# Two square-ReLU MLPs: first layer as seven Strassen block products per 512 outputs instead of four dense tiles

## The chip, the cores and the metric

The program runs on one core of a Trainium2 chip. The metric is device time in microseconds (us). The engines are TensorE (PE; its weight loads are listed as PEld), VectorE (DVE), ScalarE (ACT), GpSimd (POOL) and SyncE (SP), which sends transfers. Each engine runs its own instructions in order and waits on semaphores of the others.

## What is computed

The reference is two layers of one network and two of another, over 512 tokens of width 1024. The change concerns only the MLPs of the second network, one in each of its layers (named s0 and s1 in the kernel):

```python
D_MODEL = 1024
SEQ = 512
D_FF_2 = 4 * D_MODEL

def _sq_relu_mlp_2(h, w1, w2):
    return jnp.square(jax.nn.relu(h @ w1)) @ w2
...
        h_lat = h_lat + mod_l[5] * _sq_relu_mlp_2(
            _modulate(_rmsnorm(h_lat, norm2_g[i]), mod_l[3], mod_l[4]), mlp_w1[i], mlp_w2[i])
```

Everything is in float32. h is 512 x 1024, w1 1024 x 4096 and w2 4096 x 1024.

## The kernel before

**Precision.** Activations lie feature-major in SBUF: eight tiles of 128 features by 512 tokens. Each float32 factor is split into a high part, rounded to the type float32r, and a low part, the remainder. A product is three matmuls: high by high, low by high, high by low. The matmul is `pe_dense`; L732 are its two matmuls with the high activations, L736 the one with the low activations.

**Weight tiles.** A weight tile is 128 x 1024 (eight 128 x 128 blocks, 512 KB). SP's queue sends it to a ring of four slots (`raw`), ScalarE makes the high part (`act_split`, L482) in a ring of three (`whi`), VectorE the low part (`dve_split`, L489), which overwrites the raw tile (`wlo` is the same memory). All four engines follow one list, `tile_order`; at step i of it ScalarE and VectorE split the tile that is up to two places ahead.

**An MLP** (`second_mlp`, then `mlp`) has four rounds. A round makes 1024 of the 4096 hidden features, in eight fc1 tiles, and then adds their part to the outputs, in eight fc2 tiles. Every tile is 24 matmuls of 512 columns. An fc1 tile ends in one PSUM bank; ScalarE takes the ReLU (L1118), VectorE squares (L1142), ScalarE makes the high part (L1120), VectorE the low part (L1145). An fc2 tile is added to x by VectorE (L790, `dve_add_gated`).

**Jobs.** During s0 the next layer's modulation is computed by 48 VectorE instructions over a 128 x 1024 tile (L597), spread over the 64 steps of the MLP by `modulation`; s1 has none.

**Start of an MLP.** After the norm, `dve_second_h` scales a tile of x (L2260), ScalarE makes high part and full value (L2268, L2272), GpSimd the low part (L2279). The first two fc1 tiles run side by side, so that matmuls start with the first of the eight tiles of h.

## Time and profile before

| | |
|---|---|
| median of three runs | 3029.77 us (3029.25 to 3034.2) |
| span of the profiled execution | 3031.0 us |
| TensorE busy | 2885.6 us, 95% |
| VectorE, ScalarE, GpSimd busy | 1611.5, 1070.0, 335.6 us |
| matmul lines of the dense products, L732 and L736 | 42% of the chain that ended last |

The profiled execution's span is the time that it is compared by; it stands 1.2 us above the median of the runs. Busy time counts the compute instructions alone. The chain that ended last is followed back from the last instruction to whatever released each step. Since matmuls overlap, the record of one is longer than the distance to the next; a rate is read from the distance between starts, or from a stretch of many.

### The profile page before, as it was taken

To read this page: it belongs to the slowest core of one execution; us is meant where nothing else is said; L and a number is where in the kernel's file an instruction comes from. 1 tells how busy PE (TensorE), PEld (TensorE's weight loads), DVE (VectorE), ACT (ScalarE), POOL (GpSimd) and SP (SyncE) were. 2 spreads that over 40 slices of the span, in tenths; PEclk is the share of its full clock that TensorE was granted. 3 is DMA by queue.
4 is the path that set the end of the run, shared out by engine and by line. 5 is a ranking of instruction groups with operands and counts; after the bars stand their busy time and mean duration, and the time that the engine had idled before them with its cause. 6 is when DMAs were issued, how large, how long until landed. Compare 5 with 4: busy or idle time off the path is not lost.

```text
span 3031.0 us, 39732 instructions
## 1 busy us (share of the span) xinstructions
PE 2885.6 (95%) x16034; PEld 2261.3 (75%) x16034; DVE 1611.5 (53%) x2502; ACT 1070.0 (35%) x1791; POOL 335.6 (11%) x371
## 2 busy tenths in 40 slices
PE   7999999999999988999999998998899999899998
PEld 6766667888888856767677776776668887678886
DVE  3656544656566656754554446637635555344433
ACT  4245443312222242653432335213542233343222
POOL 2022211200000030321201002001410000110000
PEclk9999999999999999999999999999999999899999
DMA  7222001556565511001322322211025555123232
GB/s 279 81 101 71 15 15 42 188 195 209 170 211 183 172 55 42 15 8 49 103 90 91 104 91 70 94 56 56 20 94 176 169 174 167 65 83 96 92 97 77
DMA packets 88477, 315.73 MB, mean 104 GB/s; under 512 B 9991, under 2 KB 12295, under 8 KB 88040
## 3 DMA queue, kind: packets, MB, share of 16 engines
q1 hardware_dynamic: 59040, 213.94, 21.3%
q10 hardware_dynamic: 29256, 99.26, 9.9%
q8 instruction: 128, 2.10, 0.3%
q14 instruction: 53, 0.43, 0.0%
HBM read 311.06 MB, written 2.10 MB: 103 GB/s over the span
## 4 chain that ended last, share of the span: by engine, by line
PE 56%; DVE 3%; ACT 2%; issue 1%; POOL 1%; DVEq 0%; ACTq 0%; POOLq 0%
PE bank L732 28%; PE bank L736 14%; PE bank L1235 2%; PE bank L3033 1%; PE bank L1296 1%; PE bank L1252 1%; PE bank L1727 1%; PE bank L2122 1%; PE bank L1846 1%; PE bank L2810 1%; PE bank L842 1%; PE bank L3109 0%; PE bank L1244 0%; PE bank L3125 0%; ACT t L482 0%
## 5 line engine op out<-in xcount | busy, mean ns | idle before, releaser
L732 PE MATMUL bank<-t 128*128 128x512 f32 x6368 | 1737.3, 373 | 22.8 <-ACT t L1038 7.6
L732 PEld LDWEIGHTS bank<-t 128*128 128x128 f32 x6368 | 1102.2, 189 | 275.0 <-issue 48.5
L736 PE MATMUL bank<-t 128*128 128x512 f32 x3184 | 1057.5, 370 | 6.6 <-POOL t L1047 6.5
L736 PEld LDWEIGHTS bank<-t 128*128 128x128 f32 x3184 | 550.7, 189 | 125.1 <-POOL t L1047 11.3
L482 ACT ACTIVATE t<-t 128x1024 fp32r<-128x1024 f32 x350 | 367.3, 1053 | 698.7 <-PE bank L736 455.0
L489 DVE TENSOR_TENSOR t<-t 128x1024 fp32r<-128x1024 f32 x350 | 430.8, 1234 | 317.9 <-ACT t L482 316.1
L790 DVE SCALAR_TENSOR_TENSOR t<-bank,t 128x512 f32<-128x512 f32 x192 | 129.8, 694 | 351.3 <-PE bank L736 334.4
L597 DVE SCALAR_TENSOR_TENSOR t<-t 128x1024 f32<-128x1024 f32 x176 | 210.3, 1223 | 2.8 <-DMA t<-in_mod 2.7
L1142 DVE TENSOR_TENSOR t<-t 128x512 f32<-128x512 f32 (+1 forms) x128 | 98.7, 771 | 177.9 <-ACT t L1118 177.9
L1436 POOL TENSOR_SCALAR t<-t 128x768 f32<-128x768 f32 (+3 forms) x160 | 125.7, 789 | 524.4 <-DVE t L1404 524.3
L1118 ACT ACTIVATE t<-bank 128x512 f32<-128x512 f32 (+1 forms) x128 | 83.1, 649 | 242.5 <-PE bank L736 241.1
L1235 PE MATMUL bank<-t 64*128 64x384 f32 (+2 forms) x768 | 137.0, 475 | 16.3 <-ACT t L1334 5.1
L1145 DVE TENSOR_TENSOR t<-t 128x512 fp32r<-128x512 f32 (+1 forms) x128 | 97.7, 763 | 96.2 <-ACT t L1120 96.2
L1379 DVE TENSOR_REDUCE t<-bank 128x1 f32<-128x768 f32 (+1 forms) x120 | 96.7, 846 | 88.8 <-PE bank L1244 67.3
L1324 ACT ACTIVATE t<-bank 128x384 f32<-128x384 f32 (+1 forms) x160 | 73.6, 460 | 174.3 <-PE bank L1252 173.9
L1120 ACT ACTIVATE t<-t 128x512 fp32r<-128x512 f32 (+1 forms) x128 | 87.8, 686 | 124.5 <-DVE t L1142 124.5
L858 ACT ACTIVATE t<-t 128x512 f32<-128x512 f32 (+1 forms) x64 | 43.8, 684 | 248.6 <-DVE t L790 182.8
L1252 PE MATMUL bank<-t 128*128 128x128 f32 x784 | 121.8, 284 | 9.5 <-DVE t L1390 6.7
L1252 PEld LDWEIGHTS bank<-t 128*128 128x128 f32 x784 | 86.8, 142 | 58.9 <-issue 30.7
L1334 ACT ACTIVATE t<-bank,t 128x768 f32<-128x768 f32 (+3 forms) x160 | 124.1, 780 | 14.0 <-DVE t L1379 8.0
L1296 PE MATMUL bank<-t 128*64 128x128 f32 x1568 | 104.9, 281 | 2.0 <-DVE t L1410 2.0
L1235 PEld LDWEIGHTS bank<-t 64*128 64x128 f32 x768 | 67.5, 189 | 52.3 <-issue 22.9
(317 smaller groups left out, 2263.2 us busy)
## 6 DMA issues: line engine op xcount, KB each, us to landing
t<-in_mod ACTq DMA_DIRECT2D x176, 512.0 KB, 3.9
t<-in_l0fc SPq DMA_DIRECT2D x64, 512.0 KB, 4.2
t<-in_l1fc SPq DMA_DIRECT2D x64, 512.0 KB, 3.4
t<-in_s0fc SPq DMA_DIRECT2D x64, 512.0 KB, 4.1
t<-in_s1fc SPq DMA_DIRECT2D x64, 512.0 KB, 3.4
t<-in_mod SPq DMA_DIRECT2D x48, 512.0 KB, 4.5
t<-in_mixin SPq DMA_DIRECT2D x24, 512.0 KB, 3.4
t<-in_l0in SPq DMA_DIRECT2D x12, 512.0 KB, 3.5
```

The lines of the kernel that those rows point to most:

```text
L482: act.activation(whi[:, a % NS, :], raw[:, a % NR, :], ACT.Copy).then_inc(*up("act_whi", a))
L489: dve.tensor_tensor(wlo[:, a % NR, :], raw[:, a % NR, :], whi[:, a % NS, :].bitcast(F32), ALU.subtract).then_inc(*up("dve_wlo", a))
L597: dve.scalar_tensor_tensor(x, x, 1.0, sil[:, :], ALU.mult, ALU.mult, accum_out=modt[L][:, j, s:s + 1]).then_inc(*up("dve_job", (name, n)))
L732: pe.matmul(acc.ap[:, o:o + m], w[:, ws], Hh[:, k, o:o + m], start=k == 0 and w is hi, stop=False)
L736: ins = pe.matmul(acc.ap[:, o:o + m], hi[:, ws], Hl[:, k, o:o + m], start=False, stop=k == NK - 1)
L790: ins = dve.scalar_tensor_tensor(x[:, o:o + n], acc.ap[:, o:o + n], mcol(L, part, k, s), x[:, o:o + n], ALU.mult, ALU.add)
L1142: dve.tensor_tensor(r2[m % 2][:, 0:n], a, a, ALU.mult).then_inc(*up("dve_asq", (name, e)))
L1235: ins = pe.matmul(places[side][:, 512 * r + o:512 * r + o + m], g["q"][side](c), g["k"][side][:, k0:k0 + m], start=r not in begun, stop=last)
L1252: ins = pe.transpose(turns[r].ap[:, P * b:P * b + P], p[:, P * i:P * i + P], mat("ident"))
L1296: ins = pe.matmul(b6.ap[64 * side:64 * side + 64, 0:P], g["v"][side](kb), PT[(2 * u + side) % 3][:, r, b, :], start=i == 0, stop=i == len( ...
L1334: act.activation(keys_of(p, g), scores_of(ps[side], g), ACT.Exp, bias=row[:, 7:8], accum_out=row[:, 3:4]).then_inc(*ps[side].freed((tag, u ...
L1436: pool.tensor_scalar(x, x, stat(u, side)[:, 7:8], 1.0, ALU.mult, ALU.mult).then_inc(*up("pool_prob", (tag, u, side)))
```

## The change

In s0 and s1 the fc1 product is no longer made tile by tile. Four output tiles (512 hidden features) make a **quad**: outputs, contraction and tokens are each halved, and the 2 x 2 block product is made by seven block products P0 to P6 (Strassen's scheme in Winograd's form) instead of eight. A round has two quads, called A and B below, and then its eight fc2 tiles, which stay as they were.

- **TensorE**: a block product is 24 matmuls of 256 columns, each with a 128 x 128 weight block; a quad is 168 of them, where four tiles were 96 of 512 columns. It ends in one PSUM bank (`fours`, taken in the order 0, 1, 2, 3, 0, 1, 2).
- **Weight blocks**: a quad loads four blocks (places 0, 4, 5, 3 of its seven) and makes four sums and differences of them: k1 = k4 + k5, k2 = k1 - k0, k4 = k0 - k4, k6 = k3 - k2. The first two are made by VectorE; k4 and k6 by GpSimd, but in quad 0 by VectorE. All seven are split into high and low parts. Since the low part overwrites the raw block, the split of block 0 waits for k2 and for k4 (`dve_split`).
- **Token blocks**: of h, seven operands (quarters of h and differences of them) are made once at the start of the MLP: four differences, two by VectorE and two by GpSimd (`difference`), and each split into a high part by ScalarE (`high`) and a low part by VectorE (`low`).
- **Results**: ScalarE copies P0 and P1 from PSUM to SBUF, VectorE adds P2 and P4 to earlier ones (`partial`), GpSimd makes two more sums in SBUF (`corner_parts`), VectorE finishes the four corners of the quad (`corner_sum`: an addition out of PSUM for three of them and a square-ReLU in one instruction for each); high and low parts follow (`corner_high`, `corner_low`).
- **Rings**: from the mixer's output projection on, nine weight slots instead of four and four high slots instead of three, in memory that the mixer has released. SP's transfers follow the new slots.

The core of the diff:

```diff
+    def quad(self, name, Q):
+        keys = [(name, Q, p) for p in range(7)]
+        self.start[len(self.keys)] = (name, Q)
+        for p, key in enumerate(keys):
+            self.use(key)
+            self.phase[key] = p
+        for p in (0, 4, 5, 1, 3, 2, 6):
+            self.alloc.append(keys[p])
+            if p in BLOCKS:
+                self.block[keys[p]] = 4 * Q + BLOCKS.index(p)
...
+BLOCKS = (0, 4, 5, 3)
+NR, NS, NM, NE = 4, 3, 3, 14
+XR, XS = 5, 1
...
+def quad_order(t, name):
+    for q in range(4):
+        t.quad(name + "fc1", 2 * q)
+        t.quad(name + "fc1", 2 * q + 1)
+        for m in range(NK):
+            t.tile((name + "fc2", 8 * q + m))
+    t.mark((name, "end"))
...
+    def sum_engine(key):
+        return "pool" if key[2] in (4, 6) and key[1] else "dve"
...
+    def block_sum(eng, Q, name, key, a, b, op):
+        wait_slot(Q, key)
+        for x in (a, b):
+            Q.wait_ge(*(landed_at(x) if x in seq.block else sum_at(x)))
+        eng.tensor_tensor(landed_of(key), landed_of(a), landed_of(b), op).then_inc(*up(f"{name}_sum", key))
+    def block_sum3(eng, Q, name, k):
+        Q.wait_ge(*sum_at(k[1]))
+        for x in (k[0], k[4]):
+            Q.wait_ge(*landed_at(x))
+        eng.tensor_tensor(landed_of(k[4]), landed_of(k[0]), landed_of(k[4]), ALU.subtract).then_inc(*up(f"{name}_sum", k[4]))
...
     def dve_split(a):
-        DVEQ.wait_ge(*at(f"tile_in{a % NR}", a))
+        key = seq.keys[a]
+        if seq.phase.get(key) == 2 and sum_engine(quad_keys(a - 2)[6]) == "dve":
+            k = quad_keys(a - 2)
+            block_sum(dve, DVEQ, "dve", k[6], k[3], k[2], ALU.subtract)
+        DVEQ.wait_ge(*block_at(key))
         DVEQ.wait_ge(*at("act_whi", a))
-        dve.tensor_tensor(wlo[:, a % NR, :], raw[:, a % NR, :], whi[:, a % NS, :].bitcast(F32),
-                          ALU.subtract).then_inc(*up("dve_wlo", a))
+        if key in seq.phase:
+            k = quad_keys(a - seq.phase[key])
+            for x in {0: (k[2], k[4]), 1: (k[2],), 2: (k[6],), 3: (k[6],), 5: (k[1],)}.get(seq.phase[key], ()):
+                DVEQ.wait_ge(*sum_at(x))
+        dve.tensor_tensor(low_of(key), landed_of(key), high_of(key).bitcast(F32), ALU.subtract).then_inc(*up("dve_wlo", a))
         seq.come["lo"] = a + 1
+        if a + 2 in seq.start:
+            k = quad_keys(a + 2)
+            block_sum(dve, DVEQ, "dve", k[1], k[4], k[5], ALU.add)
+        if a + 1 in seq.start:
+            k = quad_keys(a + 1)
+            block_sum(dve, DVEQ, "dve", k[2], k[1], k[0], ALU.subtract)
+            if sum_engine(k[4]) == "dve":
+                block_sum3(dve, DVEQ, "dve", k)
...
     def second_mlp(L, N, after, columns, jobs=None):
+        name = f"s{L - 2}"
+        keys = [fc2(name, 3, m) for m in range(NK)]
         with ExitStack() as S:
-            Hh, Hl = sb(S, [P, NK, NT], F32R), sb(S, [P, NK, NT], F32R)
-            with ExitStack() as s:
-                work = [sb(s, [P, NT]) for _ in range(5)]
+            Th = sb(S, [P, 7, 4, 256], F32R)
+            with ExitStack() as here:
+                F = sb(here, [P, 8, 4, 256])
+            Tl = sb(S, [P, 8, 4, 256], F32R)
+            with ExitStack() as here:
+                work = [sb(here, [P, NT]) for _ in range(6)]
+            Ah, Al = sb(S, [P, NK, NT], F32R), sb(S, [P, NK, NT], F32R)
+            cells = [sb(S, [P, NT]) for _ in range(4)]
+            M = Norm(after, LAT, [sb(S, [P, NT]) for _ in range(4)], False, updated_at(keys, after, False))
+            steps = [None] * 3
+            pool_all = None
+            if jobs:
+                *steps, pool_all = modulation(name, sb(S, [P, 1024]), jobs, 2, 62)
             begin_stage()
             pe_picks(N)
             pe_spread(N)
-            act_norm_end(N)
-            act_second_h(N, L, 2, work, Hh, range(NK))
-            dve_norm_end(N)
-            dve_second_h(N, work, range(NK))
-            pool_second_h(N, work, Hh, Hl)
-            return mlp(L, f"s{L - 2}", N.tag, LAT, Hh, Hl, after, False, columns, jobs=jobs)
+            pe_quads(name, Th, Tl, Ah, Al, M, keys, steps[0])
+            act_quads(L, N, name, F, Th, work, Ah, cells, M, steps[1])
+            dve_quads(L, N, name, F, Th, Tl, work, Ah, Al, cells, M, columns, steps[2])
+            pool_quads(name, F, cells)
+            if jobs:
+                pool_all()
+        return M
...
+    def pe_quads(name, Th, Tl, Ah, Al, M, keys, step):
+        def phase(Q, p):
+            key, bank = quad(name, Q, p), fours[QUAD_BANKS[p]]
+            pe_tiles(key)
+            i, hi, lo = pe_weights(key)
+            PEQ.wait_ge(*bank.claim(key))
+            PEQ.wait_ge(*at("act_thi", (name, p)))
+            for pair in range(2):
+                for k in range(4):
+                    ws = slice(512 * pair + P * k, 512 * pair + P * k + P)
+                    for w in (hi, lo):
+                        pe.matmul(bank.ap[:, 256 * pair:256 * pair + 256], w[:, ws], Th[:, p, k, :],
+                                  start=pair == 0 and k == 0 and w is hi, stop=False)
+            PEQ.wait_ge(*at("dve_tlo", (name, p)))
+            for pair in range(2):
+                for k in range(4):
+                    ws = slice(512 * pair + P * k, 512 * pair + P * k + P)
+                    ins = pe.matmul(bank.ap[:, 256 * pair:256 * pair + 256], hi[:, ws], Tl[:, p, k, :], start=False,
+                                    stop=pair == 1 and k == 3)
+            ins.then_inc(*up("pe_tile", i))
...
+        def copy(Q, p):
+            c = {0: 0, 1: 3}[p]
+            key, bank = quad(name, Q, p), fours[QUAD_BANKS[p]]
+            ACTQ.wait_ge(*made(key))
+            if Q:
+                ACTQ.wait_ge(*at("dve_alo", (name, Q - 1, c)))
+            act.activation(cells[c][:, :], bank.ap, ACT.Copy).then_inc(*bank.freed(key, "act"))
...
+        def partial(Q, p):
+            key, bank = quad(name, Q, p), fours[QUAD_BANKS[p]]
+            c, before = {2: (1, 0), 4: (2, 2)}[p]
+            source = cells[{2: 0, 4: 1}[p]]
+            if Q:
+                DVEQ.wait_ge(*at("dve_alo", (name, Q - 1, c)))
+            DVEQ.wait_ge(*product_read(name, Q, before))
+            DVEQ.wait_ge(*made(key))
+            dve.tensor_tensor(cells[c][:, :], bank.ap, source[:, :], ALU.add).then_inc(*bank.freed(key, "dve"))
+        def corner_sum(Q, c):
+            x = cells[c][:, :]
+            if c == 3:
+                DVEQ.wait_ge(*at("pool_corner", (name, Q)))
+            else:
+                p = {0: 3, 2: 5, 1: 6}[c]
+                key, bank = quad(name, Q, p), fours[QUAD_BANKS[p]]
+                DVEQ.wait_ge(*(product_read(name, Q, 2) if c == 0 else
+                               at({1: "pool_part", 2: "pool_corner"}[c], (name, Q))))
+                DVEQ.wait_ge(*made(key))
+                dve.tensor_tensor(x, bank.ap, x, ALU.add).then_inc(*bank.freed(key, "dve"))
+                DVEQ.wait_ge(*bank.after(key))
+            dve.scalar_tensor_tensor(x, x, 0.0, x, ALU.max, ALU.mult).then_inc(*up("dve_a", (name, Q, c)))
...
+        dve_norm_end(N)
+        for k in range(6):
+            y_of(k)
+        difference(1, 7, 0)
+        y_of(6)
+        y_of(7)
+        low(0)
+        difference(2, 6, 1)
+        low(1)
+        for q in range(4):
+            for Q in (2 * q, 2 * q + 1):
+                for p in range(7):
+                    corners = {4: (0,), 6: (2, 3)}.get(p, (1,) if p == 0 and Q % 2 else ())
+                    own = Q - 1 if p == 0 else Q
+                    if p in (3, 5):
+                        partial(Q, p - 1)
+                    for c in corners:
+                        corner_sum(own, c)
+                    if Q == 0 and p < 5:
+                        low(p + 2)
+                    dve_tiles(quad(name, Q, p))
+                    for c in corners:
+                        corner_low(own, c)
+                    if step and p % 2 == 0:
+                        step(16 * q + 4 * (Q % 2) + p // 2)
...
+    def pool_quads(name, F, cells):
+        def difference(p, a, b):
+            for x in (a, b):
+                POOLQ.wait_ge(*(operand_made(name, x) if x < 7 else at("act_h", (name, 3))))
+            pool.tensor_tensor(F[:, p, :, :], F[:, a, :, :], F[:, b, :, :], ALU.subtract).then_inc(*up("pool_t", (name, p)))
+        def corner_parts(Q):
+            POOLQ.wait_ge(*product_read(name, Q, 1))
+            POOLQ.wait_ge(*product_read(name, Q, 4))
+            pool.tensor_tensor(cells[1][:, :], cells[1][:, :], cells[3][:, :], ALU.add).then_inc(*up("pool_part", (name, Q)))
+            POOLQ.wait_ge(*at("pool_part", (name, Q)))
+            pool.tensor_tensor(cells[3][:, :], cells[2][:, :], cells[3][:, :], ALU.add).then_inc(*up("pool_corner", (name, Q)))
+        difference(5, 3, 2)
+        difference(4, 6, 7)
+        for Q in range(8):
+            corner_parts(Q)
+            if Q < 7:
+                k = [quad(name, Q + 1, p) for p in range(7)]
+                block_sum3(pool, POOLQ, "pool", k)
+                block_sum(pool, POOLQ, "pool", k[6], k[3], k[2], ALU.subtract)
```

**VectorE, in a round of s1.** Before, while fc1 tiles run, each tile has a square, a low part and one weight split (L489). Word for word, with what each row waits for:

```order
L790 SCALAR_TENSOR_TENSOR t<-bank,t 128x512 [waits s_pe_tile]
L489 TENSOR_TENSOR t<-t 128x1024 [waits s_act_whi,s_tile_in0]
L1142 TENSOR_TENSOR t<-t 128x512 [waits s_dve_alo,s_ps1_read]
L1145 TENSOR_TENSOR t<-t 128x512 [waits s_dve_asq,s_act_ahi]
L489 TENSOR_TENSOR t<-t 128x1024 [waits s_act_whi,s_tile_in1]
L1142 TENSOR_TENSOR t<-t 128x512 [waits s_dve_alo,s_ps0_read]
L1145 TENSOR_TENSOR t<-t 128x512 [waits s_dve_asq,s_act_ahi]
L489 TENSOR_TENSOR t<-t 128x1024 [waits s_act_whi,s_tile_in2]
```

Now, from product P3 of quad A on: L2609 is `partial`, L611 the split of a weight block, L587 a sum of blocks (`block_sum`), L2621 and L2623 `corner_sum`, L2628 `corner_low`.

```order
L2609 TENSOR_TENSOR t<-bank,t 128x512 [waits s_pe_tile,s_four0_read,s_dve_alo]
L611 TENSOR_TENSOR t<-t 128x1024 [waits s_act_whi]
L587 TENSOR_TENSOR t<-t 128x1024 [waits s_tile_in4,s_tile_in5]
L2621 TENSOR_TENSOR t<-bank,t 128x512 [waits s_pe_tile,s_four2_read]
L2623 SCALAR_TENSOR_TENSOR t<-t 128x512 [waits s_four3_read]
L611 TENSOR_TENSOR t<-t 128x1024 [waits s_act_whi]
L587 TENSOR_TENSOR t<-t 128x1024 [waits s_tile_in7,s_dve_sum]
L2628 TENSOR_TENSOR t<-t 128x2x256 [waits s_dve_a,s_act_ahi]
L2609 TENSOR_TENSOR t<-bank,t 128x512 [waits s_pe_tile]
L611 TENSOR_TENSOR t<-t 128x1024 [waits s_pool_sum,s_dve_sum,s_act_whi]
L2621 TENSOR_TENSOR t<-bank,t 128x512 [waits s_pe_tile,s_pool_corner]
L2623 SCALAR_TENSOR_TENSOR t<-t 128x512 [waits s_four1_read]
```

The split that waits for s_pool_sum is that of block 0 of quad B; it stands between the reading of P4 of quad A (the L2609 ahead of it) and the corners of P5.

**GpSimd, over a whole MLP.** Before, it has eight low parts of h at the MLP's start (L2279) and nothing until the next MLP, but for a few small sums of the modulation:

```order
L2279 TENSOR_TENSOR t<-t 128x512 [waits s_pool_y,s_act_hhi,s_ps0_read,s_act_h,s_act_square,s_pe_sum]
L2279 TENSOR_TENSOR t<-t 128x512 [waits s_act_h,s_act_hhi] x7
L611 TENSOR_TENSOR t<-t 128x48 [waits s_dve_job,s_ps2_read,s_pe_spread]
L615 TENSOR_SCALAR t<-t 128x8 [waits s_pool_own]
L615 TENSOR_SCALAR t<-t 128x8
```

Now, from the start of s1: L2678 is `difference`, L2684 and L2686 are `corner_parts` of quad 0, L594 is k4 (`block_sum3`) and L587 k6 of the quad that follows. These last four rows then repeat for each quad.

```order
L2678 TENSOR_TENSOR t<-t 128x1024 [waits s_pool_hlo,s_act_h,s_dve_columns,s_dve_t,s_act_square,s_pe_sum]
L2678 TENSOR_TENSOR t<-t 128x1024
L2684 TENSOR_TENSOR t<-t 128x512 [waits s_four0_read,s_four1_read]
L2686 TENSOR_TENSOR t<-t 128x512 [waits s_pool_part]
L594 TENSOR_TENSOR t<-t 128x1024 [waits s_tile_in8,s_tile_in0,s_dve_sum]
L587 TENSOR_TENSOR t<-t 128x1024 [waits s_dve_sum,s_tile_in6,s_pe_tile]
```

GpSimd makes k4 of quad B behind the two rows of `corner_parts` of quad A, and `corner_parts` waits for the reads of P1 and P4 (s_four1_read, s_four0_read).

## Rows read from the trace of the kernel before

**Rows 1.** The page's head and section 1 (busy us, share of span, count).

```profile
span 3031.0 us, 39732 instructions
PE 2885.6 (95%) x16034; PEld 2261.3 (75%) x16034; DVE 1611.5 (53%) x2502; ACT 1070.0 (35%) x1791; POOL 335.6 (11%) x371
```

**Rows 2.** Busy time by stretch: us, each engine's busy time and count, granted clock.

```profile
2280.00:2325.00 45.00, 45.00 (x195) 36.21 (x194) 25.94 (x35) 11.17 (x12) 0.00 (x0) 1.00 0.56 179
...
2795.90:2885.50 89.60, 89.60 (x385) 72.11 (x384) 36.70 (x40) 25.90 (x32) 0.00 (x0) 1.00 0.29 94
```

**Rows 3.** Waits, 2653 to 3021 us: total us, times, longest.

```profile
ACT t L482 <- PE bank L736: 103.5, 24, 4.5
```

**Rows 4.** Timeline, VectorE: read of the first fc2 tile of a round (start, us).

```profile
2290.87 0.75 DVE L790 SCALAR_TENSOR_TENSOR t<-bank,t 128x512 f32<-128x512 f32 x1
...
2706.31 0.75 DVE L790 SCALAR_TENSOR_TENSOR t<-bank,t 128x512 f32<-128x512 f32 x1 [1.34 <-PE bank L736]
...
2795.91 0.75 DVE L790 SCALAR_TENSOR_TENSOR t<-bank,t 128x512 f32<-128x512 f32 x1 [1.34 <-PE bank L736]
```

**Rows 5.** Chain that ended last, three stretches of 256-column matmuls (start, us, what).

```profile
1187.21 8.56 PE bank L1846 x72
...
2614.35 8.11 PE bank L3109 x48
...
2625.59 2.82 PE bank L3109 x24
```

**Rows 6.** Groups by shape, VectorE and ScalarE: count, busy us, mean ns, idle before.

```profile
L489 DVE TENSOR_TENSOR t<-t 128x1024 fp32r<-128x1024 f32 x350 | 430.8, 1234 | 317.9 <-ACT t L482 316.1
...
L597 DVE SCALAR_TENSOR_TENSOR t<-t 128x1024 f32<-128x1024 f32 x176 | 210.3, 1223 | 2.8 <-DMA t<-in_mod 2.7
...
L1710 DVE TENSOR_TENSOR t<-bank,t 128x512 f32<-128x512 f32 x22 | 15.0, 684 | 22.7 <-PE bank L1705 22.2
...
L2748 DVE SCALAR_TENSOR_TENSOR t<-t 128x512 f32<-128x512 f32 x12 | 9.0, 752 | 0.4
...
L482 ACT ACTIVATE t<-t 128x1024 fp32r<-128x1024 f32 x350 | 367.3, 1053 | 698.7 <-PE bank L736 455.0 <-DVE t L597 187.2 <-PE bank L1727 25.2
...
L1120 ACT ACTIVATE t<-t 128x512 fp32r<-128x512 f32 x96 | 60.7, 632 | 87.9 <-DVE t L1142 87.9
```

**Rows 7.** Groups by shape, GpSimd.

```profile
L2704 POOL TENSOR_TENSOR t<-t 128x256 fp32r<-128x256 f32 x8 | 5.9, 734 | 0.7
...
L2279 POOL TENSOR_TENSOR t<-t 128x512 fp32r<-128x512 f32 x24 | 31.0, 1290 | 110.7 <-ACT t L2272 108.2
...
L1047 POOL TENSOR_TENSOR t<-t 128x768 fp32r<-128x768 f32 x16 | 29.4, 1839 | 131.7 <-ACT t L1038 131.7
```

**Rows 8.** Timeline, two places where GpSimd and VectorE run together.

```profile
1097.14 1.84 POOL L1047 TENSOR_TENSOR t<-t 128x768 fp32r<-128x768 f32 x1 [0.28 <-ACT t L1038]
1098.27 1.79 DVE L489 TENSOR_TENSOR t<-t 128x1024 fp32r<-128x1024 f32 x1 [8.30 <-ACT t L482]
...
1548.28 1.22 DVE L489 TENSOR_TENSOR t<-t 128x1024 fp32r<-128x1024 f32 x1
1548.51 2.14 POOL L2506 TENSOR_TENSOR t<-t 128x512 f32<-128x512 f32 x1 [3.19 <-DVE t L2465]
```

**Rows 9.** Timeline, start of the two MLPs.

```profile
2233.58 1.28 DVE L2260 TENSOR_TENSOR t<-t,bank 128x512 f32<-128x512 f32 x2 [1.21 <-PE bank L911]
...
2651.17 1.29 DVE L2260 TENSOR_TENSOR t<-t,bank 128x512 f32<-128x512 f32 x2 [1.21 <-PE bank L911]
2651.89 0.81 ACT L2268 ACTIVATE t<-t 128x512 fp32r<-128x512 f32 x1 [2.14 <-DVE t L2260]
2652.85 2.05 PE L732 MATMUL bank<-t 128*128 128x512 f32 x4 [1.72 <-ACT t L2268]
...
2678.30 0.60 ACT L1118 ACTIVATE t<-bank 128x512 f32<-128x512 f32 x1 [2.64 <-PE bank L736]
```

**Rows 10.** The page's section 6: weight transfers (count, KB each, us to landing).

```profile
t<-in_s1fc SPq DMA_DIRECT2D x64, 512.0 KB, 3.4
```

247 lines of the change are left out of this document (223 added, 24 removed).

## The prediction

> **What bounds the kernel now.** I read the busy times first [rows 1]: TensorE is busy for 95% of the span. Two stretches of the changed MLPs show no gap at all: 45.00 us of 45.00 in s0, 89.60 of 89.60 in s1, at the full granted clock [rows 2]. VectorE has 41% of load in s1 and 58% in s0. The waits agree: in s1 ScalarE's weight split waits for matmuls 103.5 us in total [rows 3]. So TensorE's matmuls set the pace, and a round costs 16 tiles: VectorE reads the first fc2 tile of two successive rounds 89.60 us apart [rows 4], which is 5.60 us for a tile and 233 ns for a matmul of 512 columns.
>
> **Fewer columns.** A product is 24 matmuls of 256 columns, each with its own 128 x 128 weights. The trace has that shape outside the MLPs: 72 in a row took 8.56 us, 119 ns each, and 24 took 2.82 [rows 5]. So a product costs 2.85 us and a quad 19.95, where four tiles took 22.40: 2.45 us saved for each of 16 quads, 39.2 us, if nothing else binds. One stretch of 48 took 8.11 us, 169 ns each; it starts just after a pause of TensorE, and I take 119.
>
> **What the other engines must add.** For an instruction that doesn't wait for its forerunner I take the record less 0.07 us, since two scalings of 0.69 us take 1.28 together [rows 9]. On VectorE a split or a block sum is then 1.16 us, an addition out of PSUM 0.63 and a square 0.69; a low part I take as an addition; a job is 1.22 [rows 6]. On GpSimd 256, 512 and 768 columns take 0.73, 1.29 and 1.84 us [rows 7]: 0.55 per 256, so a block sum of 1024 is 2.39 and a corner sum 1.27. A weight transfer lands in 3.4 us [rows 10]; the slots of quad B that come free last are those of blocks 5 and 3, sent when P0 and P2 of quad A are done (2.9 and 8.6 in the count below) and first read at 10.4 and 21.6, so I cost them at nothing.
>
> **GpSimd and VectorE together.** A split beside a GpSimd addition took 1.79 us instead of 1.23: it began at 1098.27 and ended at 1100.06, 1.08 us after GpSimd's end at 1098.98. In the other order a GpSimd addition of 512 columns took 2.14 us instead of 1.29, behind a split begun 0.23 us earlier [rows 8]. So I let each wait the other out. The Trainium skill, "SBUF — State Buffer", Who interferes with whom, says as much: a VectorE instruction with two SBUF inputs and a GpSimd instruction that reads SBUF exclude each other, for the whole of the one that was first. By that rule the trace agrees. Without the wait the sum below would be the first rival's.
>
> **The wait that comes in.** I go through a middle round of s1, with 0 at the start of P0 of quad A. VectorE reads P2 at 8.6, splits block 5 (9.2), makes k1 of quad B (10.4), the first corner and its square (11.55, 12.25), splits block 6 (12.9), makes k2 (14.1), a low part (15.25), and so comes to P4 (made at 14.25) only at 15.9, done 16.6. For that read GpSimd waits: corner sums to 17.9 and 19.2, and only then k4 of quad B, to 21.6. VectorE's next instruction is the split of block 0 of quad B, which waits for k4; and the rest of its queue (the corners of P5 and P6, the next splits) waits behind it. GpSimd goes on at once with k6, to 24.0, and holds the split up; it ends at 25.1, as in the row 1.08 us behind. TensorE finished P6 at 19.95: it waits **5.2 us**. VectorE then has a corner, two squares and the split of block 1, to 28.35 (TensorE waits 0.4), two low parts, a corner, a square and the split of block 2, to 32.1 (0.9). From there quad B runs free, to 46.4. The first fc2 tile needs quad B's last corners. GpSimd's corner sums stand behind a split and end at 45.4; corner, two squares, split and two low parts end at 50.0; the last corner's square at 51.3, its high part on ScalarE (0.63) at 52.0, and its low part behind one more split at 53.15. The fc2 tile ends at 54.1 instead of 52.0: 2.1. In sum 8.6 us of waits against 4.9 saved: from the round's start to the end of its first fc2 tile 54.1, where it was 9 x 5.60 = 50.4. **+3.7 us** a round; the other seven fc2 tiles stay covered, as VectorE needs at most 4.2 of 5.6 us there. After quad B, GpSimd's k4 and k6 fall into these tiles and cost nothing. A count without order says that it is the order that costs: in the two quads VectorE has 12 splits, 2 block sums, 10 reads of PSUM, 8 squares and 8 low parts, 33.0 us, and GpSimd has 9.9 that shut out all of it but the 6.3 of reads; 36.6 would go into the products' 39.9. In s0 five jobs make it 42.7, and that doesn't.
>
> **s0.** Its jobs stand in VectorE's queue between these steps: five in the second round's half (one after the low parts of P5, then at P0, P2, P4 of quad B, and in the last two rounds one after P6). A job of 1.22 on the path moves all that follows; ScalarE's transfer behind each job is late with it. The same walk ends the first fc2 tile at 57.9, 59.1 and 59.1 in rounds two to four: +7.5, +8.7, +8.7.
>
> **The first round** also has to make the seven token operands. In s1 VectorE's first scaling starts at 2651.17 and the first matmul at 2652.85 [rows 9]; from that start I count. Now P0 needs four scaled tiles and a split of 1024: 4.8 instead of 1.7. GpSimd's two differences (10.05 to 14.75) hold the third low part up to 15.85, P2 waits 1.8, and then VectorE needs two splits for each product besides its reads: P3 starts at 18.25, P6 at 28.45. Then the chain above: P4 is read at 30.8, k4 ends 35.8, k6 38.2, and quad B starts at 39.35; before, the fourth tile ended at 2678.3, 27.1. Quad B with the first fc2 tile takes 28.95, as above (54.1 - 25.15): 68.3, before 2706.31 - 2651.17 = 55.1 [rows 4, 9]. **+13.2.** In s0 three jobs add 2.4: 70.7 against 2290.87 - 2233.58, 57.3, less some 0.3 as VectorE came late to that read: +13.7.
>
> **Sum.** s1 13.2 + 3 x 3.7 = 24.3; s0 13.7 + 7.5 + 8.7 + 8.7 = 38.6; together 62.9. On the profiled execution's 3031.0 that is 3093.9; it stands 1.2 above the median, so **3093 us**. The larger rings and the transfers' new order I cost at nothing: the weights are never late now, and stay ahead. Outside the two MLPs only VectorE has more, three block sums of 1.16 ahead of each MLP, inside tiles of 5.6 us.
>
> **Rivals.** (1) GpSimd doesn't hold up VectorE. Then the split ends at 22.85, the round's waits shrink to 5.3 and s1's rounds cost +0.4 each, s0's some +5 with the jobs, the first rounds 8 and 13: +38, 3068. For it: the additions out of PSUM are free in any case; against it the rows. 14 in 100. (2) The chain behind P4 is hidden and TensorE binds: quad B starts on time if that split ends within 5.7 us (two products) of P4's end; I have 10.85. Then 14 quads save 2.45 each, 34.3, and the first quads still lose 27.1 against 31.3, 4.2 each: 3031 - 34.3 + 8.4 = 3005, median 3004. It would need VectorE to reach P4 at once and GpSimd to make k4 ahead of its corner sums, which stand ahead of it in the queue. 10 in 100. (3) Products run at 169 ns a matmul, 4.06 us each: P6 of quad A ends at 28.4, the wait for block 0 shrinks to 1.4, quad B ends at 58.2 and the first fc2 tile at 63.9, +13.5 a round; with the two starts about +120: 3150. Against it: the run of 72. 6 in 100. (4) Each wait of 5.2 us brings the clock down. After the pause ahead of s1 four matmuls of 512 columns took 2.05 us [rows 9], about half speed; P0 of quad B would take up to 5.7, of which the late block 1 hides most: 1.5 for each of 8 waits, 12 in all, 3105; inside my case.
>
> **Numbers.** Runs tell 0.2% (6 us) from no change. My case (3080 to 3125) 62 in 100; rival 1 14; something between 1 and no change 5; no change 3; rival 2 10; rival 3 6. Slower 87, same 3, faster 10. The bounds: the low end takes rival 1 with VectorE's steps 0.1 us shorter each (some 15 steps on the path in each of eight rounds, 12 us) and a first round half as dear, 3045; the high end the half clock, a port wait for every low part behind a GpSimd sum (1.2 x 3 a round, 29 us), and 7 for what I cost at nothing: 3141, so 3140.
>
> **What would show it.** Right: TensorE idle eight times, 4 to 7 us before P0 of a quad B, put down to VectorE's split, and that split to GpSimd; 24 matmuls of 256 columns in 2.85; splits of 1.8 to 3.5 us where GpSimd adds; s0 longer than s1 by about 14 us against their difference before. Wrong: quad B starting within 1 us of A's end, or no VectorE record longer beside GpSimd's; or a first quad within 3 us of 27.

## The result, and the profile after

The changed kernel takes **3098.66 us** (median of four runs, 3096.31 to 3104.07), the kernel before 3029.51 on the same chip: ratio **1.0227**, 95% interval 1.0212 to 1.0241, 69 us slower. The profiled execution has a span of 3102.7 us, 71.7 above that of before. The page's head, and busy time by engine:

```profile
span 3102.7 us, 42519 instructions
...
PE 2879.3 (93%) x17186; PEld 2315.6 (75%) x17186; DVE 1793.7 (58%) x2684; ACT 1102.1 (36%) x1805; POOL 440.3 (14%) x419
```

TensorE is busy 6 us less than in [rows 1] and VectorE 182 us more; TensorE's share falls from 95% to 93%. The stretch that had no gap in [rows 2] has gaps now. Busy time by stretch, from the read of one first fc2 tile of s1 to the next (us; TensorE, its weight loads, VectorE, ScalarE, GpSimd; granted clock; DMA):

```profile
2764.90:2859.41 94.51, 88.12 (x529) 78.36 (x528) 55.91 (x60) 29.96 (x34) 15.45 (x8) 0.96 0.30 90
2859.41:2952.66 93.25, 86.84 (x529) 77.27 (x528) 55.89 (x60) 29.84 (x34) 15.41 (x8) 0.98 0.30 91
```

A round takes 94.51 and 93.25 us where it took 89.60 [rows 4]. TensorE's work in it is 88.12 and 86.84 us, at a mean clock of 0.96 and 0.98; it waits for the other 6.4. In [rows 3] ScalarE waited for TensorE's matmuls; now VectorE waits for GpSimd and TensorE for VectorE (the waits, 2200 us to the end: total us, times, longest):

```profile
PE bank L2467 <- issue: 48.4, 11, 7.6
DVE t L611 <- POOL t L594: 41.9, 8, 5.3
...
DVE t L2621 <- POOL t L2686: 20.4, 8, 2.6
```

VectorE's split (L611) waits eight times for GpSimd's k4 (L594), 5.2 us each: once in every quad B. TensorE's longest waits are put down to "issue", which names no engine; the timeline shows what they are. A middle round of s1, the first corner's square, then P4 to P0 of quad B and the two squares behind it (start, us, engine and line; a bracket is idle time before):

```profile
2816.25 0.69 DVE L2623 SCALAR_TENSOR_TENSOR t<-t 128x512 f32<-128x512 f32 x1
...
2819.73 0.68 DVE L2609 TENSOR_TENSOR t<-bank,t 128x512 f32<-128x512 f32 x1
...
2820.56 1.30 POOL L2684 TENSOR_TENSOR t<-t 128x512 f32<-128x512 f32 x1 [25.26 <-DVE t L2609]
...
2821.94 1.29 POOL L2686 TENSOR_TENSOR t<-t 128x512 f32<-128x512 f32 x1
...
2823.19 2.36 POOL L594 TENSOR_TENSOR t<-t 128x1024 f32<-128x1024 f32 x1
2825.50 2.34 POOL L587 TENSOR_TENSOR t<-t 128x1024 f32<-128x1024 f32 x1
2825.67 3.25 DVE L611 TENSOR_TENSOR t<-t 128x1024 fp32r<-128x1024 f32 x1 [5.26 <-POOL t L594]
...
2829.02 3.75 PE L2467 MATMUL bank<-t 128*128 128x256 f32 x16 [5.06 <-issue]
2829.56 1.29 DVE L2623 SCALAR_TENSOR_TENSOR t<-t 128x512 f32<-128x512 f32 x2
```

VectorE reads P4 (L2609); GpSimd makes its two corner sums (L2684, L2686), only then k4 (L594), and at once k6 (L587). The split of block 0 starts when k4 is done, but its record is 3.25 us long: it ends at 2828.92, 1.08 us after the end of k6 (2827.84), as in [rows 8]. TensorE's P0 of quad B starts 0.10 us later, at 2829.02, after 5.06 us of nothing.

What TensorE's matmuls cost there (stretches: quad A; P0 and P2 of this quad B; P0 and the start of P1 of the next round's quad B):

```profile
2803.84:2823.96 20.12, 20.12 (x169) 19.92 (x167) 11.97 (x13) 9.03 (x10) 3.32 (x3) 1.00 0.35 104
2829.02:2834.28 5.26, 5.26 (x25) 5.26 (x25) 5.19 (x8) 2.18 (x3) 0.00 (x0) 0.50 0.00 0
2837.21:2840.09 2.88, 2.88 (x26) 2.88 (x25) 1.32 (x2) 1.55 (x2) 0.00 (x0) 1.00 0.54 198
2923.24:2928.30 5.06, 5.06 (x30) 5.06 (x31) 4.99 (x8) 2.18 (x3) 0.00 (x0) 0.66 0.00 0
```

Quad A takes 20.12 us, 2.87 a product, at the granted clock 1.00. P0 behind the pause takes 5.26, at 0.50, which is 1.2 of 2.4 GHz; P2 has 2.88 again. In the next round the same pause brings 0.66 over 5.06 us: part of these at the upper level. And the starts of the two MLPs (first scaling, the third low part, P2's matmuls with low operands, the read of the first fc2 tile; s0, then s1):

```profile
2236.19 3.68 DVE L2585 TENSOR_TENSOR t<-t,bank 128x512 f32<-128x512 f32 x6 [0.74 <-PE bank L1040]
...
2248.76 4.46 DVE L2597 TENSOR_TENSOR t<-t 128x1024 fp32r<-128x1024 f32 x2 [2.36 <-POOL t L2678]
...
2252.14 1.21 PE L2473 MATMUL bank<-t 128*128 128x256 f32 x8 [1.89 <-DVE t L2597]
...
2307.72 0.75 DVE L919 SCALAR_TENSOR_TENSOR t<-bank,t 128x512 f32<-128x512 f32 x1 [1.03 <-PE bank L2493]
...
2696.41 3.68 DVE L2585 TENSOR_TENSOR t<-t,bank 128x512 f32<-128x512 f32 x6 [1.21 <-PE bank L1040]
...
2764.90 0.75 DVE L919 SCALAR_TENSOR_TENSOR t<-bank,t 128x512 f32<-128x512 f32 x1 [1.31 <-PE bank L2493]
```

From scaling to read it is 71.53 us in s0 and 68.49 in s1; [rows 4, 9] give 57.29 and 55.14.

### The profile page after: what moved, and what is told of

The parts are those of the page before. It is cut to its first block, busy times and chain, and to the rows that moved or that the text cites. A ratio compares the mean times of both kernels' runs of the same rounds, so it can differ in the third digit from the quotient of the medians.

```text
span 3102.7 us, 42519 instructions
## 1 busy us (share of the span) xinstructions
PE 2879.3 (93%) x17186; PEld 2315.6 (75%) x17186; DVE 1793.7 (58%) x2684; ACT 1102.1 (36%) x1805; POOL 440.3 (14%) x419
## 4 chain that ended last, share of the span: by engine, by line
PE 47%; DVE 7%; issue 5%; ACT 3%; POOL 2%; ACTq 0%; DVEq 0%; POOLq 0%
PE bank L861 12%; PE bank L2490 7%; PE bank L865 6%; PE bank L2493 4%; PE bank L2467 3%; PE bank L1364 2%; PE bank L2473 2%; PE bank L3438 1%; PE bank L1381 1%; PE bank L1425 1%; PE bank L1856 1%; DVE t L2628 1%; DVE t L611 1%; POOL t L2684 1%; DVE t L2621 1%
## 5 line engine op out<-in xcount | busy, mean ns | idle before, releaser
L861 PE MATMUL bank<-t 128*128 128x512 f32 x4320 | 1090.1, 361 | 18.8 <-ACT t L1167 7.8
L861 PEld LDWEIGHTS bank<-t 128*128 128x128 f32 x4320 | 716.2, 189 | 171.0 <-issue 37.7
L579 ACT ACTIVATE t<-t 128x1024 fp32r<-128x1024 f32 x398 | 418.0, 1055 | 754.5 <-PE bank L865 260.1
L611 DVE TENSOR_TENSOR t<-t 128x1024 fp32r<-128x1024 f32 x398 | 515.3, 1299 | 264.5 <-ACT t L579 220.7
L865 PE MATMUL bank<-t 128*128 128x512 f32 x2160 | 656.8, 359 | 7.3 <-POOL t L1176 7.3
L865 PEld LDWEIGHTS bank<-t 128*128 128x128 f32 x2160 | 358.1, 189 | 79.1 <-POOL t L1176 11.8
L2490 PE MATMUL bank<-t 128*128 128x512 f32 x1024 | 329.1, 403 | 11.8 <-ACT t L2534 11.8
L2467 PE MATMUL bank<-t 128*128 128x256 f32 x1792 | 250.0, 295 | 58.3 <-issue 48.4
L2467 PEld LDWEIGHTS bank<-t 128*128 128x128 f32 x1792 | 238.4, 203 | 61.4 <-issue 60.8
L2490 PEld LDWEIGHTS bank<-t 128*128 128x128 f32 x1024 | 194.8, 192 | 66.0 <-ACT t L2534 17.5
L2493 PE MATMUL bank<-t 128*128 128x512 f32 x512 | 207.3, 405 | 6.1 <-DVE t L2628 6.1
L1508 DVE TENSOR_REDUCE t<-bank 128x1 f32<-128x768 f32 (+1 forms) x120 | 96.6, 846 | 88.2 <-PE bank L1373 66.9
L2473 PE MATMUL bank<-t 128*128 128x256 f32 x896 | 128.4, 286 | 3.5 <-DVE t L2597 3.5
L1381 PEld LDWEIGHTS bank<-t 128*128 128x128 f32 x784 | 87.2, 143 | 58.8 <-issue 30.7
```

The lines of the kernel that those rows point to most:

```text
L579: act.activation(high_of(key), landed_of(key), ACT.Copy).then_inc(*up("act_whi", a))
L611: dve.tensor_tensor(low_of(key), landed_of(key), high_of(key).bitcast(F32), ALU.subtract).then_inc(*up("dve_wlo", a))
L861: pe.matmul(acc.ap[:, o:o + m], w[:, ws], Hh[:, k, o:o + m], start=k == 0 and w is hi, stop=False)
L865: ins = pe.matmul(acc.ap[:, o:o + m], hi[:, ws], Hl[:, k, o:o + m], start=False, stop=k == NK - 1)
L1381: ins = pe.transpose(turns[r].ap[:, P * b:P * b + P], p[:, P * i:P * i + P], mat("ident"))
L2467: pe.matmul(bank.ap[:, 256 * pair:256 * pair + 256], w[:, ws], Th[:, p, k, :], start=pair == 0 and k == 0 and w is hi, stop=False)
```

## The experiments

Two theories were put against each other. **Order**: each engine runs its queue in order, and the chain from the read of P4 over corner sums, k4 and k6 to the split is what TensorE waits for; move a piece of it and the time comes back. **Load**: in the quads VectorE, together with what GpSimd shuts out (called exclusion below), is simply full, and a wait that is taken away comes back at the next place. A third view, that short matmuls themselves cost the time, is tested by the run with short corners. The "combined" kernel of the table has all block sums on VectorE, splits ahead of corners, the jobs in the fc2 tiles and a fifth cell (a cell is an SBUF buffer in which a corner is added up). All times below stand beside runs of the kernel before on the same chip, by the ratio to it; a ratio has an interval of about 0.0015 to each side (4.5 us). Rounds are the distances between reads of first fc2 tiles, and "first" is from s0's first scaling to its first such read, all from the timelines:

| kernel | ratio | first, s0 | rounds 2 to 4 of s0 | rounds 2 to 4 of s1 |
|---|---|---|---|---|
| before | 1 | 57.3 | 90.0, 90.8, 89.3 | 89.6, 89.6, 89.6 |
| changed | 1.0227 | 71.5 | 97.7, 98.9, 99.9 | 94.5, 93.2, 94.5 |
| k4 first | 1.0175 | 69.2 | 96.2, 97.1, 98.7 | 92.2, 91.8, 92.2 |
| sums on VectorE | 1.0161 | 68.4 | 94.8, 96.6, 97.7 | 90.9, 92.0, 92.3 |
| k6 twice | 1.0255 | 72.3 | 98.8, 100.3, 100.8 | 94.5, 94.2, 94.5 |
| jobs in fc2 | 1.0160 | 68.4 | 95.2, 92.3, 95.2 | 94.4, 93.2, 94.4 |
| k4 and split first | 1.0183 | 69.4 | 95.2, 97.1, 98.0 | 92.8, 92.4, 92.7 |
| k4 and split first, jobs in fc2 | 1.0135 | 67.8 | 94.8, 91.7, 93.4 | 92.8, 92.4, 92.7 |
| k4 and split first, jobs in fc2, fifth cell | 1.0098 | 66.5 | 93.1, 91.2, 93.0 | 91.4, 91.8, 90.0 |
| tokens on VectorE | 1.0233 | 71.0 | 98.1, 99.5, 99.1 | 94.5, 93.2, 94.5 |
| combined | 1.0056 | 66.5 | 90.8, 87.7, 91.8 | 88.9, 88.5, 89.1 |
| combined, squares on ScalarE | 1.0173 | 69.6 | 94.2, 93.4, 94.1 | 94.6, 93.2, 94.5 |
| combined, short corners (not all computed) | 0.9933 | 60.9 | 84.7, 85.0, 84.5 | 84.9, 84.6, 84.9 |
| combined, reads first | 0.9994 | 62.7 | 88.2, 86.4, 88.1 | 87.5, 87.4, 87.5 |

### k4 ahead of the corner sums

```diff
         for Q in range(8):
+            k = [quad(name, Q + 1, p) for p in range(7)]
+            if Q % 2 == 0:
+                block_sum3(pool, POOLQ, "pool", k)
             corner_parts(Q)
             if Q < 7:
-                k = [quad(name, Q + 1, p) for p in range(7)]
-                block_sum3(pool, POOLQ, "pool", k)
+                if Q % 2:
+                    block_sum3(pool, POOLQ, "pool", k)
                 block_sum(pool, POOLQ, "pool", k[6], k[3], k[2], ALU.subtract)
```

> GpSimd makes block sum k4 of quad B ahead of the corner sums of quad A instead of behind them; nothing else moves. The order theory (the wait of 5 us ahead of quad B is the chain: read of P4, two corner sums, k4, and k6 in the way): k4 is then made while VectorE is at the first corner, the split of quad B's block 0 ends about when P6 of quad A does, and the eight waits of 5 to 7 us shrink to under 1.5 in s1 and under 3 in s0; 32 us less than the changed kernel, 3067 (3055 to 3080). The load theory (VectorE with what GpSimd shuts out is simply full, and the wait goes elsewhere): waits return at other products, 3085 to 3099. A theory by which TensorE's short products themselves cost the time: no change, 3099.

The ratio is 1.0175: 16 us less (the difference of the ratios times 3030), half of what the order theory expected. Counted from 3029.5 that is 3082.5, between the two ranges, and its interval reaches into both. The timeline of the same place, one round of s1:

```profile
2803.60 2.41 POOL L594 TENSOR_TENSOR t<-t 128x1024 f32<-128x1024 f32 x1 [20.38 <-DVE t L587]
2804.15 2.40 DVE L2623 SCALAR_TENSOR_TENSOR t<-t 128x512 f32<-128x512 f32 x1
...
2813.64 2.37 POOL L587 TENSOR_TENSOR t<-t 128x1024 f32<-128x1024 f32 x1
2813.72 0.69 DVE L2621 TENSOR_TENSOR t<-bank,t 128x512 f32<-128x512 f32 x1 [2.56 <-POOL t L2686]
2814.45 2.71 DVE L2623 SCALAR_TENSOR_TENSOR t<-t 128x512 f32<-128x512 f32 x2
...
2817.08 1.21 DVE L611 TENSOR_TENSOR t<-t 128x1024 fp32r<-128x1024 f32 x1
...
2818.40 2.85 PE L2467 MATMUL bank<-t 128*128 128x256 f32 x16 [3.70 <-DVE t L611]
```

k4 (L594) is now made early, and P0 of quad B runs without a wait. But TensorE stands 3.70 us one product later, for the split of block 1 (2817.08). That split is behind the corner that waits 2.56 us for GpSimd's sums (L2621) and behind two squares (L2623) that take 2.71 us instead of 1.29, since k6 runs from 2813.64 to 2816.01. The addition out of PSUM ahead of the squares (L2621) begins 0.08 us after k6 and takes its usual 0.69 us beside it. k4 has its price too: the first square beside it takes 2.40 instead of 0.69. So the chain was as described, and cutting it at one place brought out the next wait in the same queue.

### The split of block 1 ahead of the corners

```diff
+                    if p == 6:
+                        dve_tiles(quad(name, Q, p))
                     for c in corners:
                         corner_sum(own, c)
```

> As the kernel with k4 first, and at P6 of each quad VectorE makes its weight split ahead of the two corners (2 and 3) instead of behind them. In the kernel with k4 first P0 of quad B was on time, and TensorE waited 3.7 us one product later, for the split of block 1, which stood in VectorE's queue behind the corner that waits for GpSimd's sums and behind a square held by k6. The order theory: that split is now made while GpSimd is still at its corner sums, and the wait of 3.7 goes, some 0.5 to 1.5 of it coming back at a later product: about 20 us less than with k4 first, ratio to before 1.011 (1.008 to 1.014), 3064. The load theory: it comes back whole at the next split or at the first fc2 tile, ratio 1.016 to 1.0175.

1.0183: no gain over 1.0175. P1 now waits 0.72 us, for the read of a corner, and the longer wait comes back one product later still, at P2 (one round of s1; L2688 is the second corner sum here):

```profile
2810.45 3.44 DVE L611 TENSOR_TENSOR t<-t 128x1024 fp32r<-128x1024 f32 x2
...
2812.89 2.16 POOL L2688 TENSOR_TENSOR t<-t 128x512 f32<-128x512 f32 x1
...
2821.16 1.22 DVE L611 TENSOR_TENSOR t<-t 128x1024 fp32r<-128x1024 f32 x1
...
2822.48 3.33 PE L2467 MATMUL bank<-t 128*128 128x256 f32 x16 [3.49 <-DVE t L611]
```

The two splits stand together now (L611, 3.44 us for two, as GpSimd's first corner sum comes between them); the second corner sum (L2688, 2.16 instead of 1.29) is held by them in turn, and the split of block 2 (2821.16) now comes too late for P2: TensorE waits 3.49 us where it waited 3.70 for block 1. Here the load theory's expectation came true, and a little more.

### All block sums on VectorE

```diff
     def sum_engine(key):
-        return "pool" if key[2] in (4, 6) and key[1] else "dve"
+        return "dve"
```

GpSimd's two calls of these sums are taken out of its queue.

> Block sums k4 and k6 of all quads are made by VectorE (1.16 us each) instead of GpSimd, which keeps the corner sums. VectorE has 4.6 us more of own work in every round, 14 such sums in each MLP. The order theory: the chain behind the corner sums is gone, and GpSimd shuts VectorE out 4.8 us less in each round; the waits ahead of quad B fall under 2 us: about 3070 (3060 to 3082). The load theory without exclusion (GpSimd's work was free for VectorE, and VectorE is full): 8 rounds with up to 4.6 us more, 3110 to 3135.

1.0161: 20 us less, although VectorE has 4.6 us more of its own work in a round. That refutes the load theory in the form in which GpSimd's work was free for VectorE and VectorE is full; it is inside the order theory's range, at its dear end. It doesn't show exclusion by itself, since the chain over GpSimd's k4 went with the sums. The waits, 2200 to 3080 us:

```profile
DVE t L2621 <- POOL t L2686: 40.9, 16, 2.6
...
PE bank L2467 <- issue: 17.1, 12, 1.9
```

No split waits for k4 any more, and TensorE's waits of "issue" fall from 48.4 to 17.1 us, the longest from 7.6 to 1.9. Part of them comes back elsewhere: in a middle round of s1 P0 of quad B has no wait, P1 one of 1.70 us (to 2811.91) and P2 one of 1.92 (to 2816.91). In every quad the corner of P5 now waits for GpSimd's corner sums (16 times, up to 2.6 us; it was 8 times), with the next splits behind it.

### k6 made twice

```diff
+                if Q % 2 == 0:
+                    block_sum(pool, POOLQ, "twice", k[6], k[3], k[2], ALU.subtract)
+                    POOLQ.wait_ge(*at("twice_sum", k[6]))
                 block_sum(pool, POOLQ, "pool", k[6], k[3], k[2], ALU.subtract)
```

> GpSimd makes k6 of quad B twice, one behind the other; nobody reads the first, and k6 is needed only four products later, so no chain waits for it in itself. If a running GpSimd addition shuts out VectorE's work on two SBUF operands: the split of block 0, or the first square behind it, is held 1.1 to 2.4 us longer in each of eight rounds: 9 to 19 us more, 3108 to 3118. If GpSimd doesn't hold VectorE up: no change, within 3 us of 3099.

1.0255 against 1.0227: 8.5 us more, just under the 9 to 19 of exclusion. With an uncertainty of some 7 (two intervals) the total alone hardly tells this from "no change". The rows of a round of s1 do:

```profile
2828.17 5.64 POOL L587 TENSOR_TENSOR t<-t 128x1024 f32<-128x1024 f32 x2
2828.34 3.25 DVE L611 TENSOR_TENSOR t<-t 128x1024 fp32r<-128x1024 f32 x1 [5.26 <-POOL t L594]
...
2832.22 2.74 DVE L2623 SCALAR_TENSOR_TENSOR t<-t 128x512 f32<-128x512 f32 x2
```

The two k6 take 5.64 us together, as the split comes between them, and the two squares behind the split take 2.74 us where they took 1.29: 1.45 us more, though nothing needs the k6 that was added. In s1 only one of the three rounds grew with it: P0 of quad B takes 5.26 us behind the pause, and what is late by less than that is hidden under it.

### The jobs of s0 in the fc2 tiles

```diff
         def due(step):
+            if name == "s0":
+                return range(*(len(jobs) * min(31, 8 * (x // 16) + max(0, x % 16 - 8)) // 31 for x in (step, step + 1)))
```

> The 48 modulation jobs of s0 are placed in the steps of the fc2 tiles alone (49 entries over 31 such steps) instead of evenly over quads and fc2 tiles. If VectorE's queue in the quads is what TensorE waits for, each job of 1.22 us that leaves it gives back most of itself: s0's rounds come to those of s1, 14 us less, 3085 (3080 to 3089), and the fc2 tiles cover 1.9 us of jobs in 5.6. If the jobs are hidden in both places: no change. If the fc2 tiles don't cover them: 3100 to 3110.

1.0160: 20 us less, with an uncertainty of some 7; 14 were expected. s0's first round gives back 3.1 us and the others 2.5, 6.5 and 4.8: they come to those of s1 within 1 us, and s1's didn't move. In the kernel with k4 and the split first the same edit again took 14.5 us:

> As the kernel with k4 and the split of P6 first, and the jobs of s0 in the fc2 tiles alone. The jobs theory and the order theory are about different instructions and should add: 14 us less again, ratio 1.0065 (1.004 to 1.009), 3049. If the jobs cost only because of the old order, nothing more: ratio as of the kernel without it.

1.0135 after 1.0183; the ratio that the expectation names counts from the 1.011 that the run without the edit was expected to have. In both orders, then, the jobs in the quads are a cause of their own.

### The token differences on VectorE

```diff
-        return at("pool_t" if p in (4, 5) else "dve_t", (name, p))
+        return at("dve_t", (name, p))
...
-        difference(5, 3, 2)
-        difference(4, 6, 7)
```

with the same two calls in VectorE's queue, ahead of the first product and at P2.

> The changed kernel with the two token differences (operands 5 and 4) made by VectorE instead of GpSimd. In the first round of each MLP the third low part waits 2.4 us for GpSimd's difference and is then held up by the second. The sum of the prediction (the first round is dearer by VectorE's own load: scalings, differences, two splits a product): P2's wait of 1.9 goes, VectorE takes 2.3 on, and quad B starts 0 to 2 us sooner: 0 to 4 us less in all, 3097. If GpSimd's two differences were the cause of the dear first round: 10 us or more off each MLP, 3079 or less.

1.0233: the same as the changed kernel within the interval. First scaling and P0 of quad B in s0:

```profile
2233.01 3.67 DVE L2585 TENSOR_TENSOR t<-t,bank 128x512 f32<-128x512 f32 x6 [1.21 <-PE bank L1040]
...
2271.45 3.75 PE L2467 MATMUL bank<-t 128*128 128x256 f32 x16 [7.70 <-issue]
```

Quad A ends 30.74 us after the first scaling (2271.45 less the pause of 7.70), where it was 32.27; P2's wait of 1.89 is gone. But P0 of quad B starts 38.44 us after it, where it was 38.92: the chain over k4 ends about when it ended. So GpSimd's differences are not what makes the first round dear.

### A fifth cell for GpSimd's first corner sum

```diff
+        def corner_first(Q):
...
+            POOLQ.wait_ge(*product_read(name, Q, 2))
+            if Q:
+                POOLQ.wait_ge(*at("dve_alo", (name, Q - 1, 1)))
+            pool.tensor_tensor(cells[4][:, :], cells[1][:, :], cells[3][:, :], ALU.add).then_inc(*up("pool_part", (name, Q)))
...
         def corner_parts(Q):
...
             POOLQ.wait_ge(*product_read(name, Q, 4))
-            pool.tensor_tensor(cells[1][:, :], cells[1][:, :], cells[3][:, :], ALU.add).then_inc(*up("pool_part", (name, Q)))
...
+            corner_first(Q)
+            if Q % 2 == 0:
+                block_sum3(pool, POOLQ, "pool", k)
             corner_parts(Q)
```

> As the kernel before it in this list (k4 and split first, jobs in the fc2 tiles), and GpSimd's first corner sum goes to a fifth cell: it no longer overwrites what the read of P4 needs, so it is made right behind the read of P2, and only one corner sum of 1.3 us is left behind the read of P4. The order theory: the first fc2 tile's wait (1.3 to 2.1 us, for the last corners behind GpSimd's sums) and the rest of the waits for corner 2 shrink by 1 to 2 us in each quad: 10 to 24 us less, ratio 1.001 (0.998 to 1.004). The load theory: the same work of GpSimd shuts VectorE out elsewhere, under 4 us.

1.0098: 11 us less, the lower edge of the 10 to 24 (the expected ratio again counted from a base that wasn't reached). The first fc2 tile's waits went, as expected; ahead of P2 of quad B 3.5 us stayed.

### Sums on VectorE, splits first, and then squares on ScalarE

The next kernel puts together all sums on VectorE, jobs in the fc2 tiles, the fifth cell, and splits ahead of corners at two places:

```diff
+                    if p in (0, 6):
+                        dve_tiles(quad(name, Q, p))
                     for c in corners:
                         corner_sum(own, c)
```

> Block sums k4 and k6 by VectorE; its weight split ahead of the corners at P0 of quad B and at P6 of each quad; GpSimd's first corner sum to a fifth cell behind the read of P2; the jobs of s0 in the fc2 tiles alone. By exclusion a block sum of GpSimd takes 2.4 us from VectorE and one of its own takes 1.16, so this has some 2.4 us less load in each pair of quads than the kernel with the fifth cell (ratio 1.0098) and should have shorter waits for the splits of blocks 1 and 2: TensorE waits 1 to 2.5 us a round instead of 4, ratio 1.003 (0.999 to 1.007). If order alone mattered and load didn't: 1.0098, as there.

1.0056, inside the expected range: 13 us less than with the fifth cell alone. s1's rounds lose 2.5, 3.3 and 0.9 us and are now below 89.6; exclusion makes the moved sums worth 2.4. But TensorE's clock is in the first two: with the fifth cell these rounds ran at a mean granted clock of 0.98 and 0.96, here at 1.00. In the third, at 1.00 in both kernels, the gain is 0.9 us. So this run doesn't show that the 2.4 us come back as time. One wait of over 1 us is left in a round, 2.7 us ahead of P2 of quad B:

```profile
2786.26 1.29 DVE L2625 SCALAR_TENSOR_TENSOR t<-t 128x512 f32<-128x512 f32 x2
...
2787.65 1.30 DVE L2630 TENSOR_TENSOR t<-t 128x512 fp32r<-128x512 f32 x2
...
2788.86 1.22 DVE L587 TENSOR_TENSOR t<-t 128x1024 f32<-128x1024 f32 x1
2790.19 1.23 DVE L611 TENSOR_TENSOR t<-t 128x1024 fp32r<-128x1024 f32 x1
2791.33 0.68 DVE L2623 TENSOR_TENSOR t<-bank,t 128x512 f32<-128x512 f32 x1
...
2792.16 2.15 PE L2469 MATMUL bank<-t 128*128 128x256 f32 x16 [2.73 <-DVE t L2623]
```

P2 takes the bank that P6 of quad A ended in, and its read (L2623 at 2791.33) stands behind two squares, two low parts, k6 and a split.

Then the relu and the square of the corners were taken from VectorE altogether:

```diff
+            act.activation(x, x, ACT.Relu).then_inc(*up("act_r", (name, Q, c)))
+            ACTQ.wait_ge(*at("act_r", (name, Q, c)))
+            act.activation(x, x, ACT.Square).then_inc(*up("act_a", (name, Q, c)))
+            ACTQ.wait_ge(*at("act_a", (name, Q, c)))
...
-            dve.scalar_tensor_tensor(x, x, 0.0, x, ALU.max, ALU.mult).then_inc(*up("dve_a", (name, Q, c)))
```

> As the kernel before it in this list, and the corners' relu and square are two ScalarE instructions (0.63 us each by the 512-column high part) instead of one of VectorE (0.69). VectorE has 5.5 us less in each round, ScalarE 10 us more of its idle 60. The load theory: waits of TensorE ahead of a split vanish, rounds of 85 to 87 us, ratio 0.997 (0.992 to 1.002). If the longer chain of a corner (three ScalarE instructions in a row, and high parts of weights behind them in ScalarE's queue) is what ends last, the waits move to ScalarE and the ratio is 1.003 to 1.01.

1.0173: 35 us more, beyond what either theory allowed. VectorE has less to do and waits in its queue:

```profile
2806.85 0.63 ACT L2537 ACTIVATE t<-t 128x512 f32<-128x512 f32 x1 [3.62 <-DVE t L2626]
...
2808.18 0.63 ACT L2541 ACTIVATE t<-t 128x512 fp32r<-128x512 f32 x1
...
2808.84 0.69 DVE L2631 TENSOR_TENSOR t<-t 128x512 fp32r<-128x512 f32 x1 [2.03 <-ACT t L2541]
...
2810.69 0.69 DVE L2631 TENSOR_TENSOR t<-t 128x512 fp32r<-128x512 f32 x1 [1.16 <-ACT t L2541]
...
2814.59 3.75 PE L2469 MATMUL bank<-t 128*128 128x256 f32 x16 [4.04 <-DVE t L2626]
```

Two low parts (L2631) wait 2.03 and 1.16 us, each for three ScalarE instructions in a row, with k6, the split of block 2 and the read of P6 behind it; TensorE waits 4.04 ahead of P2, and runs at half speed behind it (3.75 us for sixteen matmuls that take 2.08 elsewhere). With less load on VectorE and a longer chain the time went up: less load alone doesn't help where much stands in line behind a wait.

### Short corners: the bound of the products

The combined kernel, with its squares on VectorE again. It leaves out 448 of the 512 columns of each corner's square and of GpSimd's two sums, so it doesn't compute the MLP; the additions out of PSUM stay whole, and the one of the last corner takes its other term from another cell:

```diff
-            dve.scalar_tensor_tensor(x, x, 0.0, x, ALU.max, ALU.mult).then_inc(*up("dve_a", (name, Q, c)))
+            dve.scalar_tensor_tensor(x[:, 0:64], x[:, 0:64], 0.0, x[:, 0:64], ALU.max, ALU.mult).then_inc(*up("dve_a", (name, Q, c)))
```

> As the first kernel of this list, but the corners' squares and GpSimd's corner sums are made on 64 of 512 columns (that part of fc1's result is left out), with every instruction and wait in place: TensorE's work is unchanged, and VectorE and GpSimd have 8 us less in each round. This is the bound of the products themselves. If a product costs 2.85 to 2.9 us and only the other engines cost more: rounds of 84.7 to 86 us (quads 2 x 20.1, fc2 tiles 8 x 5.60) against 89.6 before, and the first rounds still dearer by some 8 each: ratio 0.996 (0.992 to 1.001). If products of 256 columns are themselves slower in this place (169 ns a matmul): rounds over 95, ratio above 1.01.

0.9933, 20 us faster than before. Two rounds of s1:

```profile
2700.05:2785.00 84.95, 84.90 (x529) 76.13 (x528) 53.67 (x65) 29.59 (x34) 4.82 (x4) 1.00 0.33 100
2785.00:2869.57 84.57, 84.30 (x529) 75.86 (x528) 53.67 (x64) 29.63 (x34) 5.96 (x4) 1.00 0.33 100
```

TensorE has the same 529 matmuls in the stretch as in the changed kernel, and is busy for all but 0.05 and 0.27 us: a round is 84.95 and 84.57 us against 2 x 20.12 + 8 x 5.60 = 85.04. Products at 169 ns a matmul are refuted here, and the saving of 4.9 us a round (two quads of 2.45) is real: 4.65 and 5.03 here. In the changed kernel the other engines' work kept it from showing.

### Reads first

No work is taken away; in VectorE's queue both reads of PSUM follow the split of block 1, then k6 and the split of block 2, the three squares, the split of block 3, the three low parts.

```diff
+                    if p == 6 and Q % 2 == 0:
+                        corner_add(Q, 2)
+                        corners = ()
+                    if p == 0 and Q % 2:
+                        corner_add(Q - 1, 1)
+                        dve_tiles(quad(name, Q, p))
+                        for c in (2, 3, 1):
+                            corner_square(Q - 1, c)
+                        corners = ()
```

> As the kernel with all block sums on VectorE and splits first (ratio 1.0056), whose only wait of over 1 us in a middle round is 2.7 us ahead of P2 of quad B: the bank of P6 is read (corner 1) behind two squares, two low parts, k6 and a split. Now both reads of PSUM stand directly behind the split of block 1, then k6 and the split of block 2, then the three squares, the split of block 3 and the three low parts; ScalarE's corner high parts move behind its own next weight parts in the same way. No work is added or taken away. The order theory: the wait of 2.7 us goes and with it the half clock that follows some of them; rounds of 85 to 86.5 us instead of 87.7 to 91.8, as in the run with short corners; 20 to 30 us less, ratio 0.997 (0.994 to 1.000). The load theory: VectorE has 37 of 40 us taken in the quads and the wait comes back at the split of block 3 or at the first fc2 tile: ratio 1.003 to 1.006.

**0.9994** (0.9985 to 1.0003), 3031.1 us: 19 us less again, not to be told from the kernel before, and at the dear end of the order theory's range.

```profile
2713.32:2800.80 87.48, 86.19 (x529) 76.04 (x528) 60.15 (x64) 29.72 (x34) 8.72 (x4) 1.00 0.33 97
```

TensorE is busy 86.19 of 87.48 us at the full granted clock; the wait ahead of P2 is gone, and 1.1 us at the first fc2 tile are the only waits over 0.3 in a middle round. The rounds, 86.4 to 88.2 us, are all but one longer than the 85 to 86.5 expected. Rounds two to four gain 1.2 to 4.4 us each on those of before, and the first rounds (in s0 5.4 us dearer than before) take it back. No kernel that computes all of it was measured faster than before.

## Why the prediction came out as it did

The forecast, 3093 us and slower, was right, 5.7 us below the median. By its steps:

- **TensorE binds before, and fewer columns.** Right. A product takes 2.87 us for the predicted 2.85, a quad 20.12 for 19.95, and with the corners short a round shows the 4.9 us saved. The rival of 169 ns a matmul is out.
- **GpSimd and VectorE together.** Right, and shown two ways: the split's record of 3.25 us, ended 1.08 after k6's end, and k6 made twice, where two squares took 2.74 us instead of 1.29. That block sums cost less on VectorE agrees with it, but there the chain over k4 went too. The Trainium skill, "SBUF — State Buffer", Who interferes with whom, also exempts a VectorE instruction with at most one SBUF input, outside the 2-port perf modes; by that rule the trace agrees, since in the run with k4 first the addition out of PSUM at 2813.72 took 0.69 us beside k6. The rival without hold-up (3068) is out.
- **The wait that comes in.** Right in place, cause and size: from the round's start (2803.84) k4 ended at 21.71 (predicted 21.6), k6 at 24.00 (24.0), the split at 25.08 (25.1); the wait was 5.06 (5.2), and 5.02 to 5.10 in four others; the remaining three are 6.18 in the last round of s0, and 6.65 and 7.57 in the two first rounds, where the count gives 8.05 (39.35 - 31.3). The rival by which the chain is hidden failed at the point it named: GpSimd did not make k4 ahead of its corner sums. Moving k4 there did take the wait from P0, but gave 16 us and not the 89 between 3094 and 3005, since the queue behind it was as full: that rival named a right lever and not enough of it.
- **What follows the wait.** Here the sum is mis-sized. It has quad B wait 0.4 and 0.9 us more for blocks 1 and 2, 21.25 us in all; quad B took 22.50, because P0 ran at half clock and hid those waits: 5.26 for 2.85. The prediction had this as its fourth rival, 1.5 us for each of eight waits; this round shows 1.25. Where the half clock is shorter, the round is shorter: s1's rounds are +4.9, +3.65 and +4.9, predicted +3.7 each.
- **s0.** Jobs as a cause: shown, by two runs. Rounds two to four +7.8, +8.0 and +10.7, predicted +7.5, +8.7 and +8.7. Taken out of the quads, they gave back 20 and 14.5 us, 14 expected.
- **The first round.** 68.5 us in s1, predicted 68.3; 71.5 in s0, predicted 71.0; quad B starts 38.9 us after the first scaling in both (2275.11 and 2735.26), predicted 39.35. That GpSimd's token differences don't make it dear, the run with those on VectorE shows. The runs that lighten VectorE's load and that chain have shorter first rounds (s0: 66.5 us in the combined kernel, 60.9 with short corners), but the shares of the two weren't measured.
- **Costed at nothing.** The eight stretches above make 67.5 us of the 71.7 (40.7 in s0, 26.8 in s1; predicted 62.9). 1.9 us lie between s0's last first-fc2 read and s1's first scaling (92.17 after, 90.24 before). VectorE has the three block sums ahead of s1 there, but TensorE didn't wait for them: from the first to the last fc2 read it is busy 43.30 of 43.34 us (40.7 of 40.7 before). That stretch is 2.6 us longer: it has 180 matmuls, where it had 172 before, when VectorE came late to the first of these reads (8 of 233 ns are 1.9 us), at a mean clock of 0.98 instead of 1.00; from its end to the scaling it is 0.7 us less. 2.6 lie ahead of s0's first scaling: it came between 2232.7 and 2236.2 us in the twelve other kernels that share everything ahead of s0, and at 2233.6 in the kernel before, so this is no effect of the change.

"A count without order" (36.6 us of work in 39.9) was right that the quads can be fed, as the last run shows, and wrong as a comfort: it took a new order of nearly every instruction there, the jobs elsewhere and GpSimd's block sums on VectorE, to get near.

## What to carry to other kernels

Work saved on the engine that binds counts only after a walk through the other engines' queues in order: ask for each wait what stands behind the waiting instruction. When the other engines are nearly full, a wait that is cut moves to the next link: here cutting the first link gave back half of what was expected, and cutting the second nothing, so change order, load and the place of side jobs together. A sum of two SBUF operands that GpSimd makes can be paid by VectorE as well, where VectorE comes to such an instruction meanwhile: here 1.45 us at the squares behind an added k6 and 2.03 at a split behind k6 (3.25 for 1.22), against 1.16 for making the sum itself.

## What the runs showed of the hardware

Each of the eight pauses ahead of a quad B (5.02 to 7.57 us) brought TensorE's granted clock from 1.00 to the lower level, but for different lengths: P0 and the rows behind it had a mean of 0.50 over 5.26 us in one round and 0.66 over 5.06 in the next, after pauses of 5.06 and 5.08. After pauses of 2.73 us in the combined kernel it went either way (two of them; us, busy times, granted clock):

```profile
2545.60:2550.86 5.26, 5.26 (x24) 5.26 (x25) 3.55 (x4) 3.50 (x5) 0.00 (x0) 0.50 0.05 18
2792.16:2796.00 3.84, 3.75 (x29) 3.57 (x30) 3.14 (x4) 3.23 (x5) 0.00 (x0) 1.00 0.04 15
```

One product took 5.26 us at 0.50, the other ran at 1.00; the round with the first of them took 91.8 us, the one before it 87.7. Pauses of 3.5 us went either way too: in the kernel with the fifth cell the clock was 0.50 for 5 us behind one that ended at 2893.56, and 1.00 behind one that ended at 2985.78. A wait's price for the product behind it is then its length alone or up to 2.4 us more (5.26 against 2.85), and nothing in these runs shows ahead which it will be.
